# Halves of the contraction instead of halves of the columns in the stream of expert weights, one core of Trainium2

### What does this kernel compute?

```python
def expert_choice_ffn(u, w_router, w_gate, w_up, w_down):
    cap = EC_CAPACITY_FACTOR * seq_len // N_EXPERTS          # 66
    aff = jax.nn.softmax((u @ w_router).astype(jnp.float32), axis=-1)
    gate, idx = lax.top_k(jnp.swapaxes(aff, 1, 2), cap)
    xs = u[bidx, idx]
    hdn = silu(einsum('becd,edf->becf', xs, w_gate)) * einsum('becd,edf->becf', xs, w_up)
    ys = einsum('becf,efd->becd', hdn, w_down) * gate[..., None]
    return jnp.zeros_like(u).at[bidx, idx].add(ys)
```

### What does the change do?

A unit of the stream now holds 512 of the 1024 rows and all 1024 columns, so each contiguous piece of a load is 4 KB and no longer 2 KB. Gate and up units are used row half by row half into two banks each; the second up unit and the second down unit finish their first column half ahead of the second. The scaling of the output by the gate moves from VectorE (L710) to ScalarE. The lists of the three engines are put in a new order. The number and the size of matmuls, high parts and low parts stay.

```diff
...
                     sp.wait_ge(tokens, tokens_count)
                 sp.dma_start(ring[:, s], src).then_inc(ring_in[s], 16)
 
+        def full_rows(x):
+
+            return x.rearrange("p k c -> p (k c)").rearrange("p (k c) -> p k c", c=D)
+
         def stream_moe(sp, layer):
             names = ["expert_w_gate", "expert_w_up", "expert_w_gate", "expert_w_up", "expert_w_down", "expert_w_down"]
-            half = [0, 0, 1, 1, 0, 1]
+            rows = [0, 0, 1, 1, 0, 1]
             with sp.Fori(0, NE) as e:
                 for j in range(MOE_UNITS):
                     s = moe_slots[layer][j]
                     w = a[names[j]][layer].rearrange("e (k p) c -> e p k c", p=128)
                     sp.wait_ge(ring_used[s], e + moe_base[layer][1][s])
-                    sp.dma_start(ring[:, s], w[bass.ds(e, 1), :, :, BLK * half[j]:BLK * (half[j] + 1)]
+                    sp.dma_start(full_rows(ring[:, s]), w[bass.ds(e, 1), :, 4 * rows[j]:4 * rows[j] + 4, :]
                                  .rearrange("e p k c -> p (e k) c")).then_inc(ring_in[s], 16)
 
         token_meta = sm(920, KB * NM, k=KB)
...
                 sem("moe_" + x) for x in ("idx_g", "idx_s", "gathered", "scattered", "xs_turned", "xT_in", "silu",
                                           "hidden0", "hidden1", "h_turned", "y"))
             hidden = [hidden0, hidden1]
+            up_first, down_first, y_due = sem("moe_up_first"), sem("moe_down_first"), sem("moe_y_due")
             HIGH_OF = [0, 1, 2, 0, 3, 2]
             BEFORE = [(3, 0), (1, 0), (5, 0), (0, 1), (4, 0), (2, 1)]
 
...
                 return e * per_expert + (self.l * NE * per_expert + i)
 
             def pe_body(self, pe, e, last):
-                def weights(j):
-                    s, _, _ = self.units(j)
-                    return (lambda k: self.wh[self.HIGH_OF[j]][:, k]), (lambda k: ring[:, s, k])
-
                 x = (lambda k: self.xTh[:, k]), (lambda k: self.xT[:, k])
                 hid = (lambda k: self.hTh[:, k]), (lambda k: self.hTl[:, k])
 
-                def product(b, lhs, j, ks=range(KB)):
-
+                def weights(j, part_, half):
+                    s, _, _ = self.units(j)
+                    w = full_rows(self.wh[self.HIGH_OF[j]] if part_ == 0 else ring[:, s])
+                    return lambda k: w[:, k, BLK * half:BLK * half + BLK]
+
+                def run(banks, lhs, j, rows, terms, halves_, ks=range(4)):
+
+                    for half in halves_:
+                        for a_, b_ in terms:
+                            w = weights(j, b_, half)
+                            for k in ks:
+                                ins = pe.matmul(bank[banks[half]][0:CAP, :], high(lhs[a_](4 * rows + k)), high(w(k)),
+                                                start=(rows == 0 and (a_, b_, k) == (0, 0, 0)),
+                                                stop=(rows == 1 and (a_, b_, k) == (0, 1, 3)))
+                    return ins
+
+                def whole(j):
                     pe.wait_ge(self.w_hi, self.nth(e, MOE_UNITS, j + 1))
-                    low = lambda: pe.wait_ge(self.w_lo, self.nth(e, MOE_UNITS, j + 1))
-                    return product3(pe, bank[b][0:CAP, :], lhs, weights(j), ks, ks[0] == 0, ks[-1] == KB - 1,
-                                    order=((0, 0), (1, 0), (0, 1)), before_last=low)
+
+                def rest(j):
+                    pe.wait_ge(self.w_lo, self.nth(e, MOE_UNITS, j + 1))
 
                 def used(j):
                     return ring_used[self.units(j)[0]]
...
                                            ident[0:CAP, 0:CAP])
                     ins.then_inc(self.h_turned, 1)
 
+                HIGHS, LOWS = ((0, 0), (1, 0)), ((0, 1),)
+                GATE, UP, DOWN = (0, 2), (1, 3), (4, 5)
+
+                pe.wait_ge(self.x_lo, self.nth(e, 2, 1))
+                self.freed(pe, self.hidden[0], e, 1)
+                self.freed(pe, self.hidden[1], e, 1)
+                whole(0)
+                run(GATE, x, 0, 0, HIGHS, (0, 1))
+                rest(0)
+                run(GATE, x, 0, 0, LOWS, (0, 1)).then_inc(used(0), 1)
+                whole(1)
+                run(UP, x, 1, 0, HIGHS, (0, 1))
+                rest(1)
+                run(UP, x, 1, 0, LOWS, (0, 1)).then_inc(used(1), 1)
+
                 pe.wait_ge(self.x_lo, self.nth(e, 2, 2))
-                self.freed(pe, self.hidden[0], e, 1)
-                product(0, x, 0).then_inc(used(0), 1)
-                product(1, x, 1).then_inc(used(1), 1)
-                self.freed(pe, self.hidden[1], e, 1)
-                product(2, x, 2).then_inc(used(2), 1)
+                whole(2)
+                run(GATE, x, 2, 1, HIGHS, (0, 1))
+                rest(2)
+                run(GATE, x, 2, 1, LOWS, (0, 1)).then_inc(used(2), 1)
+                whole(3)
+                run(UP, x, 3, 1, HIGHS, (0,))
+                rest(3)
+                run(UP, x, 3, 1, LOWS, (0,)).then_inc(self.up_first, 1)
+                run(UP, x, 3, 1, HIGHS, (1,))
                 turn_hidden(0)
-                product(3, x, 3).then_inc(used(3), 1)
-                pe.wait_ge(self.h_lo, self.nth(e, 2, 1))
+                run(UP, x, 3, 1, LOWS, (1,)).then_inc(used(3), 1)
+
+                pe.wait_ge(self.h_hi, self.nth(e, 2, 1))
                 self.freed(pe, self.y, e, 2)
-                product(4, hid, 4, range(4))
+                whole(4)
+                run(DOWN, hid, 4, 0, ((0, 0),), (0, 1))
                 turn_hidden(1)
                 if not last:
                     self.turn_xs(pe, e + 1, 0)
-                product(5, hid, 5, range(4))
+                pe.wait_ge(self.h_lo, self.nth(e, 2, 1))
+                run(DOWN, hid, 4, 0, ((1, 0),), (0, 1))
+                rest(4)
+                run(DOWN, hid, 4, 0, LOWS, (0, 1)).then_inc(used(4), 1)
+                whole(5)
+                pe.wait_ge(self.h_lo, self.nth(e, 2, 2))
+                run(DOWN, hid, 5, 1, HIGHS, (0,))
                 if not last:
                     self.turn_xs(pe, e + 1, 1)
-                pe.wait_ge(self.h_lo, self.nth(e, 2, 2))
-                product(4, hid, 4, range(4, KB)).then_inc(used(4), 1)
-                product(5, hid, 5, range(4, KB)).then_inc(used(5), 1)
+                rest(5)
+                run(DOWN, hid, 5, 1, LOWS, (0,)).then_inc(self.down_first, 1)
+                run(DOWN, hid, 5, 1, HIGHS + LOWS, (1,)).then_inc(used(5), 1)
 
             def high_part(self, act, e, j):
                 s, fills, _ = self.units(j)
...
 
             def act_body(self, act, e, last):
                 def silu(half):
-                    s, _, n = self.units(2 * half)
+                    s, _, n = self.units(2)
                     act.wait_ge(ring_used[s], e + n + 1)
                     self.freed(act, self.hidden[half], e, 1)
                     act.activation(self.sg[:, half * BLK:half * BLK + BLK], bank[2 * half][0:CAP, :],
...
                                    bank[6][:, 0:4 * CAP].rearrange("p (k c) -> p k c", k=4),
                                    ACT.Copy).then_inc(self.h_hi, 1)
 
+                def out_rows(half):
+                    if half:
+                        s, _, n = self.units(5)
+                        act.wait_ge(ring_used[s], e + n + 1)
+                    else:
+                        act.wait_ge(self.down_first, self.nth(e, 1, 1))
+                        self.freed(act, self.scattered, e, 16)
+                    act.sem_inc(self.y_due, 1)
+                    act.activation(self.y_sb[:, half * BLK:half * BLK + BLK], bank[4 + half][0:CAP, :], ACT.Copy,
+                                   scale=self.gate[:, bass.ds(e, 1)]).then_inc(self.y, 1)
+
                 self.high_part(act, e, 2)
-                silu(0)
                 self.high_part(act, e, 3)
                 self.high_part(act, e, 4)
+                silu(0)
                 silu(1)
                 hidden_high(0)
                 self.high_part(act, e, 5)
-                if not last:
-                    self.high_part(act, e + 1, 0)
                 hidden_high(1)
                 if not last:
                     self.x_high(act, e + 1, [0])
+                    self.high_part(act, e + 1, 0)
+                    self.x_high(act, e + 1, [1])
+                out_rows(0)
+                out_rows(1)
+                if not last:
                     self.high_part(act, e + 1, 1)
-                    self.x_high(act, e + 1, [1])
 
             def xT_copy(self, dve, e, halves_=range(2)):
                 for half in halves_:
...
 
             def dve_body(self, dve, e, last):
                 def hidden_values(half):
-                    s, _, n = self.units(2 * half + 1)
-                    dve.wait_ge(ring_used[s], e + n + 1)
+                    if half:
+                        s, _, n = self.units(3)
+                        dve.wait_ge(ring_used[s], e + n + 1)
+                    else:
```

(20 more changed lines are left out.)

### What does the profiler show before the change?

One profiled execution on the slowest core, in us unless ns is written; L12 is line 12 of the kernel. 1 busy time (PEld: TensorE's weight loads), 2 busy tenths in 40 slices (PEclk: granted clock), 3 DMA queues, 4 the chain that ended last, 5 costly groups with the idle time before them and its releaser, 6 DMA issues. The chain is left out here.

```text
span 2257.6 us, 24717 instructions
## 1 busy us (share of the span) xinstructions
PE 2028.4 (90%) x9272; PEld 1309.3 (58%) x9272; DVE 1502.4 (67%) x1650; ACT 1052.0 (47%) x1005; POOL 484.5 (21%) x198
## 2 busy tenths in 40 slices
PE   6999998794799999999949997998849999999997
PEld 4777654574455555555527775665635555555554
DVE  4646265526688888888844434463378888888886
ACT  3431232301566666766632222341136666666664
POOL 1000010100143342433322201000012424334241
PEclk9999966895899999999979996588859999999999
DMA  5222300015599999999931224121429999999994
GB/s 163 75 75 78 112 1 12 14 63 189 209 363 378 365 372 371 366 378 365 365 118 38 75 75 143 45 66 39 186 83 341 368 370 368 374 369 370 370 369 156
DMA packets 250551, 487.46 MB, mean 216 GB/s; under 512 B 17492, under 2 KB 26196, under 8 KB 250488
## 3 DMA queue, kind: packets, MB, share of 16 engines
q1 hardware_dynamic: 228000, 444.76, 55.0%
q0 software_dynamic: 7168, 17.32, 3.5%
q10 hardware_dynamic: 15320, 24.53, 3.1%
HBM read 467.59 MB, written 17.30 MB: 215 GB/s over the span
## 5 line engine op out<-in xcount | busy, mean ns | idle before, releaser
L624 DVE TENSOR_TENSOR ring_r<-ring,arena_r 128x4096 fp32r<-128x4096 f32 x192 | 848.6, 4420 | 118.5 <-ACT arena_r L619 116.8
L147 PE MATMUL bank<-arena_r 128*66 128x512 f32 x3072 | 758.2, 396 | 2.9 <-DVE arena_r L638 2.9
L619 ACT ACTIVATE arena_r<-ring 128x4096 fp32r<-128x4096 f32 x192 | 692.4, 3624 | 131.9 <-PE bank L147 118.5
L147 PEld LDWEIGHTS bank<-arena_r 128*66 128x66 f32 x3072 | 414.6, 137 | 277.7 <-issue 4.9
L147 PE MATMUL bank<-ring_r,arena_r 128*66 128x512 f32 (+2 forms) x2024 | 518.5, 397 | 16.0 <-DVEq L124 10.8
L147 PEld LDWEIGHTS bank<-ring_r,arena_r 128*66 128x66 f32 (+2 forms) x2024 | 291.9, 145 | 197.4 <-DVEq L124 11.3
L147 PE MATMUL bank<-ring_r 128*128 128x512 f32 x896 | 216.9, 393 | 0.0
L147 PEld LDWEIGHTS bank<-ring_r 128*128 128x128 f32 x896 | 166.0, 188 | 35.4
L729 POOL DMA_INDIRECT h_mid<-arena,small x16 | 79.5, 4970 | 351.1 <-DVE arena L710 351.1
L729 POOL DMA_INDIRECT out_h<-arena,small x16 | 75.6, 4723 | 355.8 <-DVE arena L710 355.8
L717 POOL DMA_INDIRECT arena<-h_normed,small x32 | 135.1, 4221 | 28.9 <-POOL small L714 27.9
(11 more groups left out here) (277 smaller groups left out, 1918.6 us busy)
## 6 DMA issues: line engine op xcount, KB each, us to landing
ring<-in_expert_w_gate SPq DMA_DIRECT2D x64, 2048.0 KB, 13.4
ring<-in_expert_w_up SPq DMA_DIRECT2D x64, 2048.0 KB, 14.1
ring<-in_expert_w_down SPq DMA_DIRECT2D x64, 2048.0 KB, 11.1
ring<-in_even_w_in SPq DMA_DIRECT2D x8, 2048.0 KB, 9.2
ring<-in_odd_w_in SPq DMA_DIRECT2D x6, 2048.0 KB, 8.6
uT<-in_rpb_tiles ACTq DMA_DIRECT2D x16, 512.0 KB, 3.9
ring<-in_even_w_out SPq DMA_DIRECT2D x2, 2048.0 KB, 8.3
arena<-h_mid ACTq DMA_DIRECT2D x8, 512.0 KB, 5.3
```

Source lines behind the costliest of these rows:

```text
L147: ins = pe.matmul(ps, high(still[a_](k)), high(moving[b_](k)), start=start and first, stop=stop and last)
L619: act.activation(high(self.wh[self.HIGH_OF[j]]), ring[:, s], ACT.Copy).then_inc(self.w_hi, 1)
L624: dve.tensor_tensor(high(ring[:, s]), ring[:, s], part(self.wh[self.HIGH_OF[j]]), ALU.subtract).then_inc(self.w_lo, 1)
```

### How fast was the old version?

| what | before |
|---|---|
| time, median of 3 runs | 2249.07 us (2224.0 to 2257.28) |
| profiled execution: slowest of those times, and span in the trace | 2257.28 us, 2257.6 us |
| PE (TensorE) busy | 2028.4 us, 90% |
| DVE (VectorE) busy | 1502.4 us, 67% |
| ACT (ScalarE) busy | 1052.0 us, 47% |
| DMA over the span | 487.46 MB, 216 GB/s |
| DMA queue of the weights | 228000 packets, 444.76 MB |

### What was expected?

TensorE bounds the kernel before; after, a ScalarE-VectorE chain of 42.7 to 43 us a turn adds 7.5 us in each of 30 turns, 225 us, plus 5 us for edges: 2249 + 230 = 2479 us, range 2430 to 2535.

### Did it help?

Run time went up by 9.3%.

| what | before | after |
|---|---|---|
| time, median | 2252.21 us (4 runs, 2224.0 to 2257.28) | 2440.96 us (4 runs, 2439.34 to 2444.87) |
| ratio to before | | 1.0935, 95% interval 1.0869 to 1.1001 |
| span of the profiled execution | 2257.6 us | 2438.2 us |
| PE, DVE, ACT busy | 2028.4, 1502.4, 1052.0 us | 2091.3, 1465.8, 1077.4 us |
| packets of the weight queue, its share of the DMA engines | 228000, 55.0% | 129696, 49.1% |

The account below looks back on a forecast made before the run.

Parts of the forecast that it names:

- TensorE bounds the kernel before: In an expert of the kernel before, matmuls and transposes fill 34.46 of 35.43 us; TensorE idles 1.0 us for hidden rows.
- The new lists chain ScalarE and VectorE: Next expert's high parts 0 and 1 on ScalarE wait for VectorE's token copies, behind low parts 5 and 0.
- The sum of a turn, 42.7 to 43 us: One turn of the chain between experts: steps of 42.1 us, with handovers 42.7 to 43, against 35.43 before.
- The nine long steps: Low parts 0 to 4 (22.1 us) and 5 (4.4), high parts 0, 1 and 5 (10.9) in one turn.
- The short steps and the estimated handovers: In one turn: hidden product 0.7 us, two outputs 1.2, about seven small steps 2.8, a dozen handovers of 0.05 each.
- 30 turns at 7.5 us, 225 us: Each of 30 turns from one expert to the next takes 7.5 us more than 35.43, 225 us in all.
- 5 us more for the edges: Outside the 30 turns, 5 us are added to the time.
- The total: Whole kernel: 2249 + 230 = 2479 us; likeliest 2480; slower by over 2% at chance 0.94.
- the 2249 us on which the forecast was built: Starting time of the whole kernel, to which the forecast added 230 us.
- Larger pieces win at most TensorE's slack: Weight loads: DMA needs its 368 GB/s only to keep TensorE's pace, so larger pieces win at most its 1.0 us idle.
- A lower clock in TensorE's gaps as a risk: While TensorE waits, its clock may fall, which would put the time in the upper part of 2430 to 2535 us.

### Why was the prediction right, and where its sum was off?

The kernel became slower, 2440.96 us against 2252.21 us, because ScalarE now makes the next expert's high parts 0 and 1 only after the high parts of its tokens. Those come from VectorE behind low parts 5 and 0, while VectorE in turn needs the high parts 0 and 1. The two engines wait for each other twice an expert: ScalarE stood idle for 5.17 us and 4.83 us, VectorE for 3.08 us and 4.22 us, and the turn from expert to expert went from 35.43 to 41.91 us. With nothing changed but these two high parts moved ahead of the token high parts again, the turn was 34.97 us and the kernel took 2222.61 us.

- **TensorE bounds the kernel before.** Right. It was busy for 34.46 of 35.43 us. With the two high parts moved ahead in the changed kernel it binds again, at 393.09 of 400 us busy.
- **The new lists chain ScalarE and VectorE.** Right, and each link was seen. Moving only high part 0 ahead took 3.20 us off the turn, moving only high part 1 took 4.35 us. The kernel before, given ScalarE's late high parts alone, got the same two waits on VectorE (4.0 and 2.4 us): its turn was 40.28 us where nothing else was late, and 45.4 us on average, since in all other turns the gather of the tokens came some 7 us late as well. The Trainium skill, PSUM — Partial Sum Buffer, section "Engine vs sequencer instructions", says that the queues of ScalarE, VectorE and GpSimd are strictly first in, first out. The trace agrees: ScalarE was idle for 5.17 us at its token high part while the work behind it, high part 0, needed nothing more; moved ahead, it ran in that time.
- **The sum of a turn, 42.7 to 43 us.** Too high; it measured 41.91. The steps are the right ones, and two terms are too large. The nine long steps (low parts 0 to 5, high parts 0, 1 and 5) were put at 37.4 us from their mean durations of 4.42 and 3.62 us; in the turn of 41.91 us they make 36.8 us from start to start. A low part is followed by the next step on VectorE 4.33 us after its start, since the recorded durations of back-to-back instructions overlap by about 0.1 us; where the other engine goes on, as from high part 0 at 2047.39 to low part 0 at 2051.03, it takes 3.64 us. The short steps and the estimated handovers between the engines were put at 5.3 to 5.6 us and measured 5.1.
- **30 turns at 7.5 us, 225 us.** The count held, the size of the added time per turn was 6.5 us: 195 us.
- **5 us more for the edges.** Wrong in sign: outside the turns the changed kernel was 15 us shorter. The last expert of a layer prepares no next one, so the two engines have no such waits there, and the first and the last expert of a layer together were 3 us shorter in each layer. The other 9 us lie in parts that the change leaves alone. No run shows where these gains come from.
- **The total.** The sum of 2479 us was 38 us too high. The turns were put 30 us too high and the edges 20 us; against that, the two profiled executions, from which these are read, differ by 181 us, and the medians by 192 us from the 2249 us on which the forecast was built. The range of 2430 to 2535 us held the result near its lower end, 11 us inside.
- **Larger pieces win at most TensorE's slack.** Right, and less than that: with the two high parts moved ahead, pieces of 4 KB and of 2 KB gave the same turn, 34.971 and 34.972 us, at 370 to 375 GB/s. (The kernel with 2 KB pieces loads halves of the columns where halves of the rows are used, so it does the same amount of work on other numbers than the reference.) The Trainium skill, Perfetto Trace Analysis, section "DMA Optimizations", recommends going from 2 KB to 4 KB where a kernel is bound by its DMAs. These turns were not: the weights' share of the DMA engines' time fell from 55.5% to 53.3%, and the turn stayed.
- **A lower clock in TensorE's gaps as a risk.** It showed and cost next to nothing. In layer 1 of the changed kernel turns at a mean granted clock of 0.96 and of 1.00 both took 41.90 us. Leaving aside the first turn of each layer (42.7 us), three turns were longer than the rest, by 0.3 to 0.5 us, each right behind a turn at 0.92, about 1 us in all.

What the rest of the change is worth was hidden by the waits: with ScalarE's two high parts ahead, the turn is 0.46 us shorter than before, and the ratio of the times is 0.9883 (0.9812 to 0.9953). Of the 23.6 us between those two profiled executions 13.9 lie in the turns. Which of its parts brings that (TensorE's order, VectorE's list, or the output rows on ScalarE) was not taken apart, but for the size of the pieces, which adds nothing to it.

### What carries over to other kernels?

When two engines work through ordered lists and feed each other, go round one turn of the lists by hand with the durations from the profile: for each long step, ask whether it stands behind a short one that waits for the other engine. A long step whose inputs are ready belongs ahead of a short step that has to wait; here moving two steps of 3.6 us ahead of the steps that wait was worth 9% of the kernel (2440.96 to 2222.61 us). Busy shares alone don't show this: no engine was over 86% busy in the slow kernel, and the work per turn was the same as in the fast one.

### What did the runs show of the hardware that was not expected?

GpSimd's instructions took longer beside VectorE's subtractions of one SBUF tensor from another (the low parts). The same scatter took 1.51 us where it was issued into VectorE's idle 4.22 us in the changed kernel, and 4.94 us in the kernel before, beside a low part. The timeline of the changed kernel on GpSimd:

```profile
2058.32 1.51 POOL L781 DMA_INDIRECT out_h<-arena,small  x1 [30.46 <-ACT arena L704]
2059.32 0.72 POOL L766 COPY small<-small 66x1 uint32 x1
```

And that of the kernel before, first on GpSimd, then on VectorE:

```profile
1933.63 4.94 POOL L729 DMA_INDIRECT out_h<-arena,small  x1 [20.81 <-DVE arena L710]
1945.07 3.19 POOL L725 COPY small<-small 66x1 uint32 x1 [0.93 <-DMA out_h<-arena,small]
```

```profile
1943.79 4.42 DVE L624 TENSOR_TENSOR ring_r<-ring,arena_r 128x4096 fp32r<-128x4096 f32 x1
```

A copy of 66 numbers took 3.19 us and ended at 1948.26, VectorE's subtraction at 1948.21. In the changed kernel, with VectorE idle, a copy of the same shape took 0.72 us. The Trainium skill, SBUF — State Buffer, section "Who interferes with whom", says that a VectorE instruction with two SBUF inputs contends with a GpSimd instruction that reads SBUF; the two ends 0.05 us apart agree with that. In the kernel before with ScalarE's new order the scatter took 14.09 us while low parts ran on VectorE with only short steps between them. Low parts beside it are not enough to explain that: in the changed kernel with the two high parts moved ahead it was issued into an unbroken run of four low parts (1946.96 to 1964.38) and took 4.13 us.

```profile
1948.63 4.13 POOL L780 DMA_INDIRECT out_h<-arena,small  x1 [19.15 <-ACT arena L704]
```

What sets the length of a scatter stays open. In the kernel before, TensorE did not wait for the gather behind it in the turns, so the longer scatter cost nothing there; with ScalarE's new order the late gather became a wait of some 7 us in every turn but the first of each layer.

The granted clock of TensorE fell in the stretch where it waited for ScalarE, to a mean of 0.83 over 10 us, between stretches at full clock (windows view of the changed kernel):

```profile
1920.00:1930.00 10.00, 8.86 (x41) 4.86 (x40) 6.43 (x5) 3.94 (x2) 0.00 (x0) 1.00 0.88 323
1930.00:1940.00 10.00, 6.62 (x22) 3.50 (x22) 5.29 (x4) 9.86 (x6) 2.70 (x3) 0.83 0.89 322
1940.00:1952.60 12.60, 12.60 (x55) 7.28 (x54) 12.60 (x3) 6.85 (x4) 2.06 (x1) 1.00 0.77 277
```

The 16 matmuls behind the wait took 5.48 us here and 3.95 us in the turn at full clock (TensorE's timeline, this turn first), so part of them ran at the lower of the clock's two levels, 1.2 and not 2.4 GHz:

```profile
1935.27 5.48 PE L584 MATMUL bank<-arena_r 128*66 128x512 f32 x16 [3.38 <-ACT arena_r L661]
```

```profile
2060.96 3.95 PE L584 MATMUL bank<-arena_r 128*66 128x512 f32 x16 [3.40 <-ACT arena_r L661]
```

TensorE makes this up within the turn: the next one took 41.90 us like its neighbours. In the turn ahead of the one shown the fall was deeper, a mean of 0.71 over 10 us, and 0.92 over the turn. TensorE was still behind at its end, when the hidden rows were due: it began to transpose them 1.16 us after VectorE had started to make them and not 0.81. The turn shown, which begins there, took 42.21 us and not 41.90.
